# Reordering the passage from the token mixer to the second feed-forward layer

**Trace summary.** The page is one execution under the profiler, slowest core; times in us unless marked ns, Lnnn a source line. Parts: engine busy times, 40 slices in busy tenths (PEclk is TensorE's granted clock), DMA queues, the critical chain, the costliest instruction groups (busy, mean ns, idle before and its releaser), DMA issues.

```text
span 1175.6 us, 24182 instructions; the slowest of 8 cores (1164.5 to 1175.6 us)
## 1 busy us (share of the span) xinstructions
PE 1114.5 (95%) x6350; PEld 583.8 (50%) x6350; DVE 812.2 (69%) x1380; ACT 308.3 (26%) x679; POOL 357.5 (30%) x462
## 2 busy tenths in 40 slices
PE   6899999999999999988999887999999999999996
PEld 5544444444544444565777643444444454444453
DVE  3788777677676675546888757876766777766647
ACT  3323131203231211145454422121211122212113
POOL 3235262303342641001111103352523034326302
PEclk7999999999999999999999999999999999999999
DMA  8898687857393646761312367672727264628224
GB/s 204 125 156 126 110 123 143 106 86 101 49 123 46 100 63 92 116 110 27 47 37 46 83 100 115 102 108 37 127 37 126 37 110 72 126 55 143 56 37 161
DMA packets 91770, 110.72 MB, mean 94 GB/s; under 512 B 49216, under 2 KB 49344, under 8 KB 91648
## 3 DMA queue, kind: packets, MB, share of 16 engines
q0 software_dynamic: 39232, 75.77, 42.9%
q1 hardware_dynamic: 52272, 33.21, 12.6%
q10 hardware_dynamic: 144, 0.20, 0.0%
HBM read 163.36 MB, written 10.03 MB: 147 GB/s over the span
## 4 chain that ended last, share of the span: by engine, by line
PE 79%; DVE 9%; issue 7%; DMA 4%; ACT 1%; DVEq 1%; POOL 0%; POOLq 0%; ACTq 0%
PE ps L1503 37%; PE ps L1564 27%; PE ps L1460 6%; PE ps L1538 3%; PE ps L1587 3%; PE ps L1628 2%; DVE scr L1334 2%; DMA wts<-ffn_up 1%; DVE scr L1363 1%; DMA wts<-w_in 1%; PE ps L1605 1%; DVE xres L1386 1%; DVE wts L1244 1%; DMA at<-pool_w 1%; DVE hp L1197 1%
## 5 line engine op out<-in xcount | busy, mean ns | idle before, releaser
L1564 PE MATMUL ps<-wts,at 128*128 128x512 bf16 x1408 | 332.3, 379 | 1.0 <-DVE xres L1303 1.0
L1503 PE MATMUL ps<-hT,wts 128*128 128x512 bf16 x1248 | 297.6, 380 | 8.5 <-DVE scr L1257 2.5
L1303 DVE SCALAR_TENSOR_TENSOR xres<-ps,xres 128x512 f32<-128x512 f32 x270 | 184.4, 689 | 121.6 <-PE ps L1564 120.5
L1503 PE MATMUL ps<-tx,wts 128*128 128x512 bf16 x936 | 222.3, 380 | 0.7 <-DVE wts L1244 0.6
L1564 PEld LDWEIGHTS ps<-wts,at 128*128 128x128 bf16 x1408 | 137.2, 98 | 165.6 <-issue 3.1
L1503 PEld LDWEIGHTS ps<-hT,wts 128*128 128x128 bf16 x1248 | 119.9, 98 | 159.8 <-issue 22.5
L1014 POOL TENSOR_TENSOR wts<-wts 128x512 bf16<-128x512 bf16 x172 | 192.7, 1156 | 0.9 <-DMA wts<-ffn_up 0.2
L924 POOL DMA_DIRECT2D wts<-ffn_up x45 | 31.9, 709 | 396.8 <-PE ps L1538 196.8
L1503 PEld LDWEIGHTS ps<-tx,wts 128*128 128x128 bf16 x936 | 91.5, 98 | 112.2 <-issue 4.4
L1077 ACT ACTIVATE scr<-ps 128x512 f32<-128x512 f32 x78 | 46.6, 598 | 221.4 <-PE ps L1503 221.4
L1084 ACT ACTIVATE scr<-scr 128x512 f32<-128x512 f32 x78 | 49.3, 632 | 205.7 <-DVE scr L1274 205.7
(11 more groups left out here) (88 smaller groups left out, 950.7 us busy)
## 6 DMA issues: line engine op xcount, KB each, us to landing
wts<-ffn_down POOLq DMA_DIRECT2D x44, 512.0 KB, 9.7
wts<-ffn_gate POOLq DMA_DIRECT2D x43, 512.0 KB, 7.4
wts<-ffn_up POOLq DMA_DIRECT2D x43, 512.0 KB, 7.6
xres<-xp SPq DMA_DIRECT2D x16, 512.0 KB, 10.5
yp<-xres SPq DMA_DIRECT2D x16, 512.0 KB, 2.7
wts<-w_in POOLq DMA_DIRECT2D x3, 768.0 KB, 15.2
gbc<-norm_ffn SPq DMA_DIRECT2D x2, 512.0 KB, 13.9
wts<-w_out POOLq DMA_DIRECT2D x2, 512.0 KB, 16.1
```

Source lines behind the costliest of these rows:

```text
L1303: e.scalar_tensor_tensor(out=xs_, in0=ps[bank_of[u]][:, 0:512], scalar=0.5, in1=xs_, op0=ALU.mult, op1=ALU.add).then_inc(v_res, 1)
L1503: ins = e.matmul(ps[bank][:, :], lhsT=blkw(u.P, u.mat, W_OF[u.m])[:, 128 * k:128 * (k + 1)], rhs=rhs_of(h, u.m)[:, k, :], start=(u.m in (3 ...
L1564: ins = e.matmul(ps[bank_of[u]][:, 0:n], lhsT=a, rhs=wd(P)[:, j, c0:c0 + n], start=(k == 0), stop=(k == len(mm) - 1))
```

**Old kernel.**

- time, median of 3: 1175.34 us (1175.18 to 1176.05)
- the profiled execution: 1177.16 us; span of its slowest core 1175.6 us
- spans of the 8 cores: 1164.5 to 1175.6 us
- busy, slowest core: TensorE 1114.5 us (95%), VectorE 812.2 (69%), GpSimd 357.5 (30%), ScalarE 308.3 (26%)
- TensorE busy and granted clock, 680 to 690 us: 4.75 of 10 us, 0.98
- 690 to 700 us: 10.00, 0.85
- 700 to 710 us: 8.97, 1.00
- 710 to 720 us: 6.16, 0.83
- 720 to 730 us: 8.43, 1.00

**Computes.**

```python
def layer_step(x, conv_hist, pool_hist, p0, ...):
    x = x + 0.5 * swiglu(rmsnorm(x, norm_ffn1), ffn1_gate, ffn1_up, ffn1_down)
    h = rmsnorm(x, norm_mix)
    proj = h @ w_in                      # 1024 -> 4 x 512: [B | C | u | p]
    conv_out, new_conv = short_conv(gc * u, conv_hist, conv_w)   # causal, 3 taps
    y_conv = gb * conv_out
    y_pool, new_pool = multi_scale_pool(p, pool_hist, p0, pool_w, pool_scale)
    x = x + jnp.concatenate([y_conv, y_pool], axis=-1) @ w_out
    x = x + 0.5 * swiglu(rmsnorm(x, norm_ffn2), ffn2_gate, ffn2_up, ffn2_down)
    return rmsnorm(x, norm_final), new_conv, new_pool
# swiglu: (silu(h @ w_gate) * (h @ w_up)) @ w_down, hidden width 2816
```

**Change tried.** vhalo gets its own buffer, and the wait for the ncp store before the first token sum becomes a wait for the last copy into vhalo. Block 3 of group 7 follows block 2 at once, and the output of group 8 comes behind it. The plain units take banks 2 and 3 first, for which they wait for the copies of B; the units in banks 0 and 1 wait for C*u. The output of group 7 is split: its first tile after two plain units, its second tile after all four. The gate and up weights of pair 23 are asked for after the matmuls of block 3, before the square of tile 16. The store of the prompt states, the norm of tile 16 and six of the weight sums of pair 23 take other places in the list.

```diff
@@ strassen
         put((PR, P, 0, 1), (VW, P, 0))
...
+        if P == 23:
+            put((WC, 23, 0, 7), (WC, 23, 0, 6))
...
         put((PR, P, 0, 5), (VV, P, 0))
...
+        if P == 23:
+            put(*[(WC, 23, 1, k) for k in (2, 7, 6)])
@@ first_pair
         if h == 2:
-            self.add(gu[0], gu[1], (TC, h, 2), (TC, h, 4), gu[2], (TC, h, 1), *w[0], *w[1], gu[3])
+            gu = [(GU, P, jj, tok + 512 * k, 512, 1 - jj) for k in range(2) for jj in range(2)]
+            self.add(gu[0], gu[1], (TC, h, 2))
+            self.out(7, 0, 0), self.out(7, 0, 1)
+            self.add((HP, 16, 0), (TR, 16, False), (SQ, 14), gu[2], (TC, h, 4), (TC, h, 1), *w[0], *w[2], gu[3])
             self.add(*self.load(P + 2, "g"), *self.load(P + 2, "u"))
-            self.last_out()
-            self.add((TC, h, 3), (TC, h, 0), *w[2], *w[3], *w[4])
+            self.add((TC, h, 3), (TC, h, 0))
+            self.out(7, 1, 0), self.out(7, 1, 1)
+            self.add((LW, 22, "d"), (LW, 23, "d"), (LW, 24, "d"), (LW, 25, "d"))
+            self.add(w[1][0])
@@ mixer
             self.conv(g, 2)
             self.behind(g, 2, CA, TB)
             self.halo(g, 3)
+            if final:
+                self.conv(g, 3)
+                self.add((LW, 23, "g"), (LW, 23, "u"))
+                self.mean(g, 2)
+                self.behind(g, 3, CA, TB)
+                self.behind(g, 2, CB)
+                self.mean(g, 3)
+                self.behind(g, 3, CB)
+                self.out(before, 0, 0)
+                self.out(before, 0, 1)
+                self.history(7, 0), self.history(7, 1)
+                self.add((LD, "prompt_states"), (SQ, 16))
+                return
...
-            if final:
-                self.mean(g, 2)
             self.behind(g, 2, CB)
-            if final:
-                self.mean(g, 3)
...
-            if final:
-                self.add(*norm(16, 0))
...
-        self.history(7, 0), self.history(7, 1)
-        self.add((LW, 23, "g"), (LW, 23, "u"))
-
-    def last_out(self):
-
-        for j in range(4):
-            self.out(7, j // 2, j % 2)
-            if j == 1:
-                self.add((SQ, 14))
-        self.add((LD, "prompt_states"), (LW, 22, "d"), (LW, 23, "d"), (LW, 24, "d"), (LW, 25, "d"))
@@ build_nc
+    VH = nc.alloc_sbuf_tensor("vhalo", [128, 8], F32)
...
-    vhalo = TX[:, 2820:2828].rearrange("p (g e) -> p g e", g=4)
+    vhalo = VH[:, :].rearrange("p (g e) -> p g e", g=4)
@@ VectorE, token sums
                     elif u.h == 2 and u.k == 2:
-                        e.wait_ge(q_st[2], 16)
+                        e.wait_ge(a_keep, 4 * 8)
@@ TensorE, plain units
-                        if u.P == 22:
-                            e.wait_ge(a_c, LASTMIX)
+                        if u.P == 22 and u.bk == 1:
                             e.wait_ge(a_b, LASTMIX)
+                        elif u.P == 22:
                             e.wait_ge(v_cu, LASTMIX)
```

More of the change, by code:

```diff
@@ L500, in mixer @@
                 self.add((FO, 0, 0), (FO, 0, 1))
-            if not final:
-                self.mean(g, 0)
+            self.mean(g, 0)
             if k > 1:
                 self.add((SQ, tiles[0]))
-            if not final and MIX_ORDER[k + 1] != 8:
+            if MIX_ORDER[k + 1] != 8:
                 self.halo(MIX_ORDER[k + 1], 0)
             self.behind(g, 3, CB)
-            if not final:
-                self.mean(g, 1)
+            self.mean(g, 1)
             if ahead[1:]:
```

**Outcome.** New time over old: 0.9965, so close to no change.

The changed kernel takes 1171.6 us against 1175.2 us, a ratio of 0.9965 (95% interval 0.9954 to 0.9976): faster by about 4 us, above the range that was forecast. (Some executions here ran with one die at a lower clock; they are left out of all ratios.) The profiled execution took 1172.68 us, with a span of 1171.1 us on its slowest core, core 3; the spans of the 8 cores now run from 1154.3 to 1171.1 us.

What follows compares the result with a forecast made beforehand. TensorE should set the pace between mixer and second feed-forward half, but VectorE stops it: 11.1 us idle plus 2.7 us slow clock, 13.8 - 2.3 = 11.5 us, so 1175.3 - 11.5 = 1163.8 us, range 1160.8 to 1168.5.

Steps and rivals of the forecast that it cites:

- the first plain units: First plain gate/up units: most of TensorE's 5.25 us idle before them should go, leaving about 0.8 us for B's copy.
- the first Strassen addition: Before it VectorE does the last operand sum (1.23 us) and two residuals; about 1.5 us of waiting was left.
- The aliased halo: After the last mixer group: VectorE waited 5.72 us for the ncp store; the change removes that store from the path.
- the 3.33 us before the last output's second half: TensorE's idle time there, said to begin with the aliased halo and counted in the 11.1 us of idle time.
- 1.7 us of slow clock: Last output's 16 matmuls at a lower clock: 5.30 instead of 3.62 us, within 2.7 us of slow-clock cost.
- the 13.8 us at stake: Mixer to second feed-forward half: 11.1 us of TensorE idle time plus 2.7 us of lower clock; 2.3 left unrecovered.
- pair 23's earlier weights: Pair 23's weights are asked for earlier, listed among the change's helps; no separate size given.
- Afterwards TensorE is full, so the gain should last to the end: After the passage: the whole 11.5 us gain should remain to the kernel's end.
- The slower side: Earlier weights crowd out pair 22's, or ScalarE holds the banks: new waits of some 17 us, 1179 us; slower 0.03.

**Why the prediction was wrong.**

The prediction was 1163.8 us, a gain of 11.5 us; the kernel took 1171.6 us, a gain of 3.6 us. Faster was right, the size was not.

**The main cause.** The passage from the mixer to the second feed-forward layer became 9 to 13.5 us shorter (52.6 us on every core, 61.6 to 66.2 before), and up to some 8 us of it were given back 25 us later. There VectorE adds up blocks of pair 25's gate weights, as operands of the Strassen products. It came 12 us sooner to these sums (726.8 instead of 738.7 us), but the weights landed only 4.4 us sooner (734.0 instead of 738.4 us), because four down loads, 2 MB, were asked for ahead of them, right behind pair 24's loads, whose request had hardly moved. VectorE stood 7.34 us, TensorE behind it 5.68 us, and its granted clock then fell to 0.69 for a stretch, which cost 2.4 us more. With the gate load asked for ahead of two of the four down loads, and nothing else changed, VectorE's wait was 0.22 us, TensorE did not idle there, and the kernel took 1165.19 us, 0.9917 of the kernel before (0.9902 to 0.9931). The same order of loads in the kernel before changed nothing (1.0003), since there the weights already landed just in time (VectorE had waited 0.16 us on one core and on no other).

**Point by point.**

- That the first plain units would wait only some 0.8 us for the copy of B, instead of 5.25 us for C*u: right, 0.81 us.
- That the first Strassen addition would still cost some 1.5 us: 0.79 us, smaller.
- That the aliased halo (the last rows of C*u, which lay in memory that the token sums overwrite and had to be stored first) began the 3.33 us before the last output's second half, with 1.7 us of slow clock behind it: right on core 2, the slowest one, wrong as a price for the others. On the seven other cores that gap was 0.2 to 1.3 us, and the halo's own buffer alone left the time where it was (1174.4 us, 0.9996 with an interval of 0.9986 to 1.0006). So part of the 13.8 us at stake was core 2's bad luck in one execution: its passage took 66.2 us, that of cores 4 and 6, which ended only 1.6 and 2.4 us before it, 62.8 (core 0, 2.2 us before it: 64.8). On cores like 4 and 6 the passage gains 62.8 - 52.6 = 10.2 us, which is an estimate of what there was to win; with the loads in the better order the kernel gained 9.7 us (1174.8 to 1165.2), and not the 11.5 that were forecast. That this is the whole of the difference is not shown.
- That pair 23's earlier weights would help: they did not matter. Asked for as late as in the kernel before, the changed kernel took 1169.96 us (0.9962).
- **"Afterwards TensorE is full, so the gain should last to the end": this step failed.** It looked at what TensorE waited for after the passage in the kernel before, which was little (0.6 us at most at one place on core 2), and not at how much time was left before it would have waited. The trace had the figure: 0.3 us between landing and use on the slowest core. From the first product with the down weights to the end the slowest core took 443.7 us, where that of the kernel before had taken 436.2.
- The slower side named weights asked for sooner that crowd out pair 22's own, and ScalarE holding the banks. Neither happened: pair 22's units waited for no weights, and ScalarE's square before the first activation cost TensorE nothing. Crowding among loads was the right kind of danger, in the wrong place: pair 25's, behind down weights that move up with the last output.

**What to carry to other kernels.**

Before a stretch of a kernel is shortened by some microseconds, read in the trace of before, for every load used in the next tens of microseconds, when it lands and when it is wanted; a gap smaller than the gain becomes a wait where the landing does not move along; a request that hangs on an event inside the shortened stretch moves, while one that hangs on an unmoved event does not. Order the loads of one queue by when they are wanted. Read the price of a wait from all cores, not from the slowest alone: the slowest can owe its place to a wait that the others do not have.

**What the runs showed beyond that.**

In the changed kernel the wait for pair 25's gate weights differed widely between cores of one execution: VectorE stood 1.52 and 3.37 us on cores 5 and 7, whose plain units began at 678 us, 3.37 us on core 2 (682 us), and 5.1 to 7.3 us on the five cores where they began at 684 us or later. From request to landing the load took 16.8 us on core 5 and 18.7 on cores 2 and 7, and 20.4 to 22.6 on the five. So the cores that came first lost least, and the spans of the 8 cores, 1164.5 to 1175.6 us before, spread to 1154.3 to 1171.1 us. Whether the cores hinder each other at the memory was not tried.

The better order leaves little to spare: on the two slowest cores of its two profiled executions the weights landed 0.1 us before VectorE started on them (with the 0.22 us wait told above in one of them), on the others 0.1 to 5.3 us before.
